# A macaron encoder step on eight cores: gate and up of the first feed-forward by seven block products instead of eight

### What does this kernel compute?

```python
def swiglu(x, w_gate, w_up, w_down):
    return (jax.nn.silu(x @ w_gate) * (x @ w_up)) @ w_down

def encoder_layer(x, past, ...):
    h = x + 0.5 * rms_norm(swiglu(rms_norm(x, ff1_pre_g), ff1_w_gate, ff1_w_up, ff1_w_down), ff1_post_g)
    mix, rows = token_mixer(rms_norm(h, mix_pre_g), past, w_in, ...)
    h = h + rms_norm(mix, mix_post_g)
    h = h + 0.5 * rms_norm(swiglu(rms_norm(h, ff2_pre_g), ff2_w_gate, ff2_w_up, ff2_w_down), ff2_post_g)
    return rms_norm(h, final_g), rows
```

### What was edited?

Gate and up of a chunk become a 2x2 block product. With the weights of gate as first row and of up as second, split by input features into halves (A11, A12; A21, A22), and the scaled input split into feature halves and slot tiles (B11, B12; B21, B22), the seven products are A11 B11, A12 B21, S1 T1, S2 T2, S3 T3, S4 B22 and A22 T4, where S1 = A21 + A22, S2 = S1 - A11, S3 = A11 - A21, S4 = A12 - S2, T1 = B12 - B11, T3 = B22 - B12, T2 = T3 + B11, T4 = B21 - T2. GpSimd forms S1 to S4 for each chunk; the seven input blocks are formed and split once, in the first chunk. Partial sums build up in PSUM: S2 and S3 add to the bank of A11, S4 adds to the bank of S1. ScalarE copies four states of these banks to SBUF, VectorE adds what else belongs to gate and up. Each product is 4 x 3 matmuls of 512 columns, so a chunk has 84 instead of 96. The weights come in halves of 256 KB. The down product of a pair of chunks now stands behind the first chunk of the next pair. The input's tiles are overwritten, so the residual's input is loaded a second time, once the last product is done, ahead of and between the first loads of the mixer's weights; the constants are loaded later still.

```diff
+BANK_X, BANK_Y, BANK_Z, BANK_V = 4, 5, 6, 7
+PRODUCT = {"A11": (BANK_X, "B11"), "S1": (BANK_Y, "T1"), "A12": (BANK_Z, "B21"), "S2": (BANK_X, "T2"), "S4": (BANK_Y, "B22"),
+           "S3": (BANK_X, "T3"), "A22": (BANK_V, "T4")}
+FIRST_ORDER = ["A11", "S1", "A12", "S4", "S2", "A22", "S3"]
+PRODUCT_ORDER = ["A11", "A22", "S1", "A12", "S2", "S4", "S3"]
+SPLIT_ORDER = ["A11", "S1", "A22", "S2", "A12", "S4", "S3"]
+ADD_ORDER = ["S1", "S2", "S4", "S3"]
+COPY_ORDER = ["g0", "u1", "g1", "u0"]
...
+H_PART = {"g0": 0, "g1": 1, "u0": 2, "u1": 3}
...
+        x_raw = at("x_raw", [P, KC, SLOTS], F32, shared)
+        operands_a = at("operands_a", [P, 4, 2, KH, TT], F32R, big)
+        operands_b = at("operands_b", [P, 3, 2, KH, TT], F32R, second)
+        sums_a = at("sums_a", [P, 4, 2, KH, TT], F32, big)
+        sums_b = at("sums_b", [P, 3, 2, KH, TT], F32, second)
...
+        op_hi = at("op_hi", [P, len(PRODUCT), KH, P], F32R, ops_at)
+        op_lo = at("op_lo", [P, len(PRODUCT), KH, P], F32R, ops_at + 4 * len(PRODUCT) * KH * P)
...
+        hidden = at("hidden", [P, H_RING, 4, TT], F32)
...
+            def load_a11(c):
+                if c:
+                    sp.wait_ge(op_added, add_n(c - 1, "S3"))
+                    sp.wait_ge(op_ready, split_n(c - 1, "A11"))
+                sp.dma_start(flat(a_raw[:, 0, :, :]), half_of(wg1, c, 0)).then_inc(a11_in, 16)
+            def load_a21(c):
+                sp.dma_start(flat(a_raw[:, 1, :, :]), half_of(wu1, c, 0)).then_inc(a21_in, 16)
+            def load_a22(c):
+                if c:
+                    sp.wait_ge(product_done, product_n(c - 1, "A22"))
+                sp.dma_start(flat(op_sum[:, op_slot("A22"), :, :]), half_of(wu1, c, 1)).then_inc(a22_in, 16)
+            def load_a12(c):
+                if c:
+                    sp.wait_ge(product_done, product_n(c - 1, "A12"))
+                sp.dma_start(flat(op_sum[:, op_slot("A12"), :, :]), half_of(wg1, c, 1)).then_inc(a12_in, 16)
+            def load_down(pair):
+                if pair:
+                    sp.wait_ge(d1_full, KC * pair)
+                for j in range(2):
+                    sp.dma_start(flat(wd_raw[:, j, :, :]), wd1[2 * pair + j, :, :]).then_inc(wd_in, 16)
...
-            load_ff1(0)
+            load_a11(0)
             sp.dma_start(gains[:], gains_d).then_inc(gains_in, 16)
+            load_x(0)
+            load_x(1)
+            load_a21(0)
+            load_a22(0)
+            load_x(2)
+            load_x(3)
+            load_a12(0)
+            for k in range(KH, KC):
+                load_x(k)
+            sp.dma_start(lamv[:], lam_d).then_inc(lam_in, 16)
+            load_down(0)
+            for c in range(1, HIDDEN):
+                if c % 2 == 0 and c > 2:
+                    load_down(c // 2 - 1)
+                load_a11(c)
+                load_a21(c)
+                load_a22(c)
+                load_a12(c)
+            load_down(FF_ITERS - 1)
+            sp.wait_ge(product_done, PRODUCTS)
             for k in range(KC):
-                sp.dma_start(resid[:, k, :], xT[k, :, :]).then_inc(x_in[k], 16)
-            load_ff1(1)
+                sp.dma_start(resid[:, k, tile(0)], xT[k, :, tile(0)]).then_inc(x_again[0], 16)
+            for j in range(2):
+                load_mix(("V", 0, j))
+            for k in range(KC):
+                sp.dma_start(resid[:, k, tile(1)], xT[k, :, tile(1)]).then_inc(x_again[1], 16)
+            load_mix(("K", 0))
+            load_mix(("Q", 0))
...
+            def product(c, op):
+                pe.wait_ge(op_ready, split_n(c, op))
+                if op == "A11" and c:
+                    pe.wait_ge(copied, copy_n(c - 1, "u0"))
+                if op == "S2":
+                    pe.wait_ge(copied, copy_n(c, "g0"))
+                if op == "S3":
+                    pe.wait_ge(copied, copy_n(c, "g1"))
+                if op == "S4":
+                    pe.wait_ge(copied, copy_n(c, "u1"))
+                if op in ("A12", "S1", "A22") and c:
+                    pe.wait_ge(combined, 3 * (c - 1) + ("A12", "S1", "A22").index(op) + 1)
+                bank, block = PRODUCT[op]
+                for k in range(KH):
+                    if c == 0:
+                        pe.wait_ge(op_lo_x, X_SPLIT_N[block, k])
+                    hi, lo = x_operand(block, k)
+                    last = split3(pe, ps[:, bank, :], op_hi[:, op_slot(op), k, :], op_lo[:, op_slot(op), k, :], hi, lo,
+                                  start=k == 0 and op in ("A11", "S1", "A12", "A22"), stop=k == KH - 1)
+                last.then_inc(product_done, 1)
...
+            def first_chunk():
+                pe.wait_ge(ones_ready, 1)
+                for n, op in enumerate(FIRST_ORDER):
+                    product(0, op)
+                    if n == 0:
+                        input_sums(range(KH))
+                    if n == 2:
+                        input_sums(range(KH, KC))
+                        pe.wait_ge(lam_prod, 1)
+                        pe.matmul(bank_pairs[1][:, 0, 0:2], ones[0:HD, :], lamp[:], start=True, stop=True).then_inc(lam_sum, 1)
+            def down_pair(pair):
+                pe.wait_ge(wd_ready, 2 * (pair + 1))
+                pe.wait_ge(hl_done, 2 * NT * (pair + 1))
+                if pair == 0:
+                    pe.wait_ge(rstd_ready, 1)
+                    pe.wait_ge(lam_exp, 1)
+                for d in range(KC):
+                    if KC * pair + d >= 2:
+                        pe.wait_ge(y_done, KC * pair + d - 1)
+                    for j in range(2):
                         for t in range(NT):
...
+            first_chunk()
+            for c in range(1, HIDDEN):
+                for op in PRODUCT_ORDER:
+                    product(c, op)
+                if c % 2 == 0:
+                    down_pair(c // 2 - 1)
...
+            def input_hi(block, j):
+                if block == "T1":
+                    act.wait_ge(t1_ready, j + 1)
+                elif block[0] == "T":
+                    act.wait_ge(t_added, X_ADD_N[block, j])
+                else:
+                    act.wait_ge(x_scaled, j + (KH if block[1] == "2" else 0) + 1)
+                act.activation(x_operand(block, j)[0], x_fp32(block, j), ACT.Copy).then_inc(op_hi_x, 1)
+            def op_high(c, op):
+                if op[0] == "S":
+                    act.wait_ge(op_added, add_n(c, op))
+                else:
+                    act.wait_ge({"A11": a11_in, "A12": a12_in, "A22": a22_in}[op], 16 * (c + 1))
+                if op == "A11" and c:
+                    act.wait_ge(product_done, product_n(c - 1, op))
+                act.activation(op_hi[:, op_slot(op), :, :], op_fp32(op), ACT.Copy).then_inc(op_hi_ready, 1)
+            def copy_out(c, part):
+                op = {"g0": "A11", "u1": "S1", "g1": "S2", "u0": "S3"}[part]
+                act.wait_ge(product_done, product_n(c, op))
+                act.activation(h_part(c, part), ps[:, PRODUCT[op][0], :], ACT.Copy).then_inc(copied, 1)
...
+            def gate_silu(c, t):
+                act.wait_ge(gate_done, NT * c + t + 1)
+                act.activation(h_part(c, f"g{t}"), h_part(c, f"g{t}"), ACT.Silu).then_inc(silu_done, 1)
+            def hidden_hi(c, t):
+                act.wait_ge(h_done, NT * c + t + 1)
+                act.activation(h_hi(c, t), h_part(c, f"g{t}"), ACT.Copy).then_inc(hh_done, 1)
+            def down_high(pair):
+                for j in range(2):
+                    act.wait_ge(wd_in, 16 * 2 * (pair + 1))
+                    act.activation(wdh[:, j, :, :], wd_raw[:, j, :, :], ACT.Copy).then_inc(wd_hi, 1)
+            def chunk(c):
+                n = c + 1
+                more = n < HIDDEN
+                if c:
+                    copy_out(c, "g0")
+                if more:
+                    op_high(n, "A11")
+                if c:
+                    copy_out(c, "u1")
+                if c % 2:
+                    down_high(c // 2)
+                gate_silu(c, 0)
+                copy_out(c, "g1")
+                if more:
+                    op_high(n, "S1")
+                    op_high(n, "A22")
+                    op_high(n, "S2")
+                gate_silu(c, 1)
+                if more:
+                    op_high(n, "A12")
+                    op_high(n, "S4")
+                copy_out(c, "u0")
+                for t in range(NT):
+                    hidden_hi(c, t)
+                if more:
+                    op_high(n, "S3")
...
+            op_high(0, "A11")
+            for j in range(KH):
+                input_square(j)
+                input_hi("B11", j)
+                input_hi("T1", j)
+                if j == 2:
+                    op_high(0, "S1")
+                    op_high(0, "A22")
+            for op in SPLIT_ORDER[3:]:
+                op_high(0, op)
+            for j in range(KH):
+                input_square(KH + j)
+                for block in ("B21", "B22", "T3", "T2", "T4"):
```

(192 more changed lines are left out.)

357 lines of the change are left out of this document (117 added, 240 removed).

### Where does the old version spend its time?

One profiled execution on the slowest core, in us unless ns is written; L12 is line 12 of the kernel. 1 busy time (PEld: TensorE's weight loads), 2 busy tenths in 40 slices (PEclk: granted clock), 3 DMA queues, 4 the chain that ended last, 5 costly groups with the idle time before them and its releaser, 6 DMA issues.

```text
span 1280.3 us, 15346 instructions; the slowest of 8 cores (1273.3 to 1280.3 us)
## 1 busy us (share of the span) xinstructions
PE 1207.6 (94%) x6432; PEld 1038.7 (81%) x6432; DVE 681.2 (53%) x902; ACT 396.6 (31%) x603; POOL 324.2 (25%) x201
## 2 busy tenths in 40 slices
PE   6999999999999999999999979899999999698887
PEld 5788888888888888888888767789998888598786
DVE  6453434343434343435343587666654444789976
ACT  6311121212121212121111454454543214444543
POOL 2101010101010101010000266223333103777764
PEclk9999999999999999999999989999999899899988
DMA  7111111111111111010102112213121114476650
GB/s 252 37 46 50 50 50 50 50 50 50 50 50 50 50 44 55 26 70 27 62 31 66 34 34 63 91 42 95 34 70 51 40 51 158 165 244 211 213 188 17
DMA packets 29525, 98.06 MB, mean 77 GB/s; under 512 B 3600, under 2 KB 6032, under 8 KB 29328
## 3 DMA queue, kind: packets, MB, share of 16 engines
q1 hardware_dynamic: 29456, 97.08, 23.2%
HBM read 94.94 MB, written 2.13 MB: 76 GB/s over the span
## 4 chain that ended last, share of the span: by engine, by line
PE 77%; DVE 12%; POOL 3%; issue 3%; ACT 2%; DMA 2%; SPq 0%; DVEq 0%; POOLq 0%; ACTq 0%
PE ps L603 37%; PE ps L758 11%; PE ps L593 7%; PE ps L595 7%; PE ps L594 7%; DVE gsum L1877 3%; POOL usum L2041 2%; PE ps L885 2%; PE ps L886 2%; PE ps L786 1%; DMA raw<-w_v 1%; PE ps L863 1%; DMA resid<-xT 1%; DVE x L1441 1%; PE ps L729 1%
## 5 line engine op out<-in xcount | busy, mean ns | idle before, releaser
L603 PE MATMUL ps<-x,wh 128*128 128x512 f32 x1376 | 368.3, 389 | 0.0
L603 PEld LDWEIGHTS ps<-x,wh 128*128 128x128 f32 x1376 | 258.2, 188 | 54.4 <-issue 0.5
L1924 POOL TENSOR_TENSOR tmp<-tmp,rstd 128x512 f32<-128x512 f32 x44 | 56.2, 1298 | 622.1 <-ACT tmp L1093 622.1
L603 PE MATMUL ps<-x,wl 128*128 128x512 f32 x688 | 211.8, 389 | 0.0
L1041 ACT ACTIVATE wh<-raw 128x1024 fp32r<-128x1024 f32 x90 | 94.3, 1050 | 233.7 <-DMA raw<-wg 218.7
L603 PEld LDWEIGHTS ps<-x,wl 128*128 128x128 f32 x688 | 129.1, 188 | 26.8
L1405 DVE TENSOR_TENSOR wl<-raw,wh 128x1024 fp32r<-128x1024 f32 x66 | 100.9, 1528 | 81.3 <-ACT wh L1041 81.3
L593 PE MATMUL ps<-hh,wh 128*128 128x512 f32 x352 | 137.3, 390 | 0.0
L594 PE MATMUL ps<-hl,wh 128*128 128x512 f32 x352 | 136.9, 389 | 0.0
L595 PE MATMUL ps<-hh,wl 128*128 128x512 f32 x352 | 136.9, 389 | 0.0
L1478 DVE TENSOR_TENSOR y<-ps,y 128x1024 f32<-128x1024 f32 x72 | 88.2, 1225 | 81.2 <-PE ps L595 78.8
(11 more groups left out here) (221 smaller groups left out, 1997.4 us busy)
## 6 DMA issues: line engine op xcount, KB each, us to landing
raw<-wg SPq DMA_DIRECT2D x44, 512.0 KB, 4.6
raw<-wu SPq DMA_DIRECT2D x44, 512.0 KB, 4.8
raw<-wd SPq DMA_DIRECT2D x44, 512.0 KB, 3.9
resid<-xT SPq DMA_DIRECT2D x8, 512.0 KB, 11.0
raw<-w_v SPq DMA_DIRECT2D x8, 512.0 KB, 5.5
raw<-w_k SPq DMA_DIRECT2D x8, 512.0 KB, 3.5
raw<-w_q SPq DMA_DIRECT2D x8, 512.0 KB, 4.2
raw<-w_o SPq DMA_DIRECT2D x8, 512.0 KB, 9.1
```

What stands on the lines that cost most here:

```text
L603: last = pe.matmul(bank[:, t, :], wa[:, slot, k, :], ra[:, k, tile(t)], start=(k == 0 and wa is wh and ra is xh), stop=(k == KC - 1 and wa ...
L1924: pool.tensor_tensor(c, c, rstd[:, tile(m % NT)], ALU.mult).then_inc(scaled_silu, 1)
```

### How long did it take before?

| | before |
|---|---|
| median of 3 runs (range) | 1282.56 us (1281.44 to 1282.85) |
| span of the profiled execution, slowest core | 1280.3 us |
| spans of the eight cores | 1273.3 to 1280.3 us |
| mean granted TensorE clock of that core, share of full speed | 0.981 |
| busy: PE, DVE, ACT, POOL | 94%, 53%, 31%, 25% |

### What did the forecast say?

TensorE was taken to bound the kernel through the first feed-forward, without a gap. From 1282.6 us, less 57 for matmuls, plus 32 for waits, 12 at the start and 5 for value weights: about 1274 us, range 1256 to 1292.

### Faster or slower?

The kernel now needs 9.5% more time.

The changed kernel took 1407.0 us (median, 1398.4 to 1413.2) beside 1282.7 us; the ratio over the executions compared is 1.0951, with a 95% interval of 1.089 to 1.1011. The profiled execution took 1408.05 us, with a span of 1406.2 us on the slowest core. The kernel was 124 us slower where 8 us less was forecast.

The account below looks back on a forecast made before the run.

Parts of the forecast that it names:

- matmuls keep their rate of 0.227 us: First feed-forward: one 512-column matmul was to stay at 0.227 us, since the down product already runs at it.
- the first chunk costs 12 us more: Chunk 0: building seven operand blocks was to start chunk 1 near 52 us instead of 40.08, costing 12 us.
- the down product leaves no wait in even chunks: Even chunks: the 21.8 us down product was to serve as slack, so no wait was priced there.
- the priced wait ahead of even chunks: Behind odd chunks, without a down product: 3.1 us in ten and 1 in chunk 1, 32 us given back.
- 12 matmuls in 96 are saved, 2.72 us a chunk, at a rate that stays: Gate and up products: 2.72 us saved per chunk, 57 us over 21 chunks, chunk 0 costed separately.
- the copy which frees bank 4 stands behind the second SiLU and two splits: ScalarE's order, chunks without a down product: the copy was to end near 22.1 us, the seven products at 19.0.
- VectorE and GpSimd stretching each other is the strongest way to a slower kernel: Slower case: sums stretch, stall grows to 5 us, start to 20, some 1296 us; slower overall had chance 0.25.
- the value weights cost the bridge 5 us: Bridge: value weights, landing in 5.65 us before, were to queue behind 2 MB of residual, 5 us more.

### Why was the prediction wrong?

The prediction was 1274 us; the kernel took 1407. The main cause: before, TensorE worked without a gap through the first feed-forward; with the change it waits, in the first chunk and twice in each pair of chunks, for chains of ScalarE, VectorE and GpSimd, and behind these waits its clock is lower. On core 2 the later start and the waits took 115 us and the clock about 34, against the 57 that the matmuls left out saved. With the order of the work on ScalarE and VectorE changed and nothing else, all operations kept, the kernel took 1.0064 times the time of before (interval 1.0011 to 1.0117) where the change took 1.0951 times. So the loss was the order; but with the order mended the change does not make the kernel faster either.

Four steps of the prediction failed: that matmuls keep their rate of 0.227 us, that the first chunk costs 12 us more, that the down product leaves no wait in even chunks, and, by its size alone, the priced wait ahead of even chunks. On core 2, which had no stretch at 0.81, the 97 us (1280.3 to 1377.1) add up like this:

| part | forecast | measured |
|---|---|---|
| matmuls left out, chunks 1 to 21 | -57 | -57 (252 x 0.227 us) |
| chunk 1 starts later | +12 | +50 (40.1 to 90.4 us) |
| waits ahead of even chunks | +32 | +42.5 (52.4 less the 9.9 of the start) |
| waits inside the down product | 0 | +22.4 |
| matmuls at lower clock | 0 | about +34 (what is left up to the last product, which came 92 us later) |
| bridge and mixer | +5 | +4.5 |
| sum | -8 | +97 |

The 34 us are a remainder, but the trace's record of the clock bears most of them out: between chunk 1 and the last product core 2 had 0.50 for 65 us in all, some 60 of them at work, where a matmul takes 0.429 us for 0.227; that is an estimated 28 us.

The slowest core, core 1, took 29 us more than core 2. It waited less (36.8 us behind the start of chunk 1, core 2 64.9) but had 0.81 for 461 us up to the last product, where a matmul takes 0.263 us; that is an estimated 60 us.

- *That 12 matmuls in 96 are saved, 2.72 us a chunk, at a rate that stays.* The saving is right: a chunk's seven products took 19.0 us at full clock. The rate was taken as given, and that failed: behind a wait of 4.6 us the same 84 matmuls took 22.0 us at a mean granted clock of 0.86. With matmuls whose results nobody reads put into two of the waits of each pair, 240 in all, core 1's clock was 1.00 from 100 us to the last product and it ended 42 us earlier.
- *That the copy which frees bank 4 stands behind the second SiLU and two splits.* Right as a mechanism, and the chain ran through the operations named. The term was under-sized: 3.1 us forecast, 4.0 to 5.1 of waiting measured on core 2. VectorE's splits beside GpSimd's sums took up to 1.78 us for 0.69. Moving ScalarE's copy and VectorE's up sums ahead took that wait to 0.8 us and core 2 to 1337.9 us.
- *That even chunks have the 21.8 us of the down product as slack.* Wrong. The down product now alternates between two pairs of banks, not four, and VectorE takes out its first sum only behind the up sums and the gating: 2.2 us of waiting ten times. With VectorE taking the first down sums ahead of these, the wait was gone and core 2 ended 21 us earlier.
- *That chunk 1 starts 12 us later.* Wrong by 38. The forecast added up GpSimd's sums; it missed the place of the work in ScalarE's program. The square of the next input tile stood there behind the splits of this tile's last sum, so four tiles went one after the other. Taking the input block by block alone gave only 8 us: TensorE then waited 7.3 us for a 2-column product of the lambda vectors, and still 9.9 us for the copy ahead of chunk 1. With this order, the copy, the sums and the lambda product all moved ahead, chunk 1 started at 71.5 us. Of the 31 us that remain, 16 are idle time of TensorE (27.3 us, before 11.0), mostly waits for VectorE's splits of the input, and 15 are busy time, mostly of matmuls at 0.43 us; what would shorten them was not tried.
- *That VectorE and GpSimd stretching each other is the strongest way to a slower kernel.* Only a part; the wait did stay near the 5 us priced for that case (4.0 to 5.1). With the same operations in another order the waits for the copy fell from 52.4 to 12.5 us.
- *That the value weights cost the bridge 5 us.* Right: they took 9.95 us to land for 5.65, and the whole part behind the last product 4.5 us more.

With all of these orders mended a pair of chunks takes 61.1 us where an iteration took 65.28, and what the first feed-forward gains by it goes back at the start (31 us) and in the bridge and mixer (573 us for 566).

### To carry to other kernels

Where TensorE works without a gap, taking matmuls out pays only if no new wait is put in: follow, for each bank, the engine that frees it, in that engine's own order, and put the operation that frees it ahead of everything it does not need. Price a wait of several microseconds not by its length alone but with the clock behind it, which on core 2 cost half as much again (about 34 us behind 65 us of waits). When one wait is taken away, look for the next semaphore in the same queue before booking the gain.

### What was not expected of the hardware?

The granted clock has a level beside 1.2 and 2.4 GHz: 0.81 of full speed. In the first feed-forward of the changed kernel it came for about 160 us at a time, on cores 0, 1, 4 and 5 alone, in pairs: cores 0 and 1 within 0.3 us of each other, cores 4 and 5 likewise. In the profiled execution each stretch began 4.8 to 6.1 us after the clock had come back from 0.50. With the waits inside the down product taken away there were more of them, with TensorE kept at work core 1 had none up to the last product, and with all orders mended the trace has none at all. Cores 0, 1, 4 and 5 hold the later blocks of the prompt, with more filled columns than the others (2, 3, 6 and 7); whether that decides it was not tried.

The level is not the change's own. In the kernel before, all eight cores had it twice late in the kernel, near 1120 and near 1235 us, for 13 to 31 us each time; core 4, in the columns of the other windows:

```profile
1119.90:1147.90 28.00, 27.91 (x207) 27.72 (x206) 24.82 (x43) 13.64 (x22) 21.66 (x13) 0.81 0.80 244
```
